# Mixer layers: where the convolution's layer norm, the key sums and the spread rows stand in TensorE's queue

## The chip, the core and the metric

One core of one Trainium2 chip runs the whole program. The metric is the device time of one execution in microseconds (us). Five engines work side by side, each through its own queue in order: TensorE (PE: matmuls, with PEld for its weight loads), VectorE (DVE), ScalarE (ACT), GpSimd (POOL) and SyncE (SP), which issues the DMA transfers. They wait for each other through semaphores.

## What is computed

A model of two layers (feed-forward, mixer, feed-forward) and one block of another kind, on 256 tokens of width 1024, in float32. The change touches the mixer, which runs once in each of the two layers. Cut to what matters:

```python
p = h @ mix_w_in[i]
qkv, z, beta_logit, a_logit, glu_in, gates = jnp.split(p, SPLITS, axis=-1)
y_a = gated_deltanet(qkv, z, beta_logit, a_logit, ...)
y_b = conformer_conv(glu_in, ...)
g_a, g_b = jnp.split(jax.nn.sigmoid(gates), 2, axis=-1)
y = (g_a * y_a + g_b * y_b) @ mix_w_out[i]
...
def conformer_conv(glu_in, pw1_b, dw_w, dw_b, ln_g, ln_b, w_o, b_o):
    a, gate = jnp.split(glu_in + pw1_b, 2, axis=-1)
    h = a * jax.nn.sigmoid(gate)
    h = causal_dwconv(h, dw_w) + dw_b
    h = jax.nn.silu(layernorm(h, ln_g, ln_b))
    return h @ w_o + b_o
```

The convolution has 31 taps. In `gated_deltanet`, q and k are divided by their norms over the 128 channels of each of 8 heads.

## The kernel before, in words

Channels lie on the 128 partitions and the 256 tokens along the free axis. The input projection of a mixer is cut into blocks of 256 output channels: 8 blocks for the GLU, 12 for q, k and v, 4 for z, 8 for the gates. Each block is 48 matmuls (three for each product of float32 parts split in a high and a low piece, lines 457 to 459), into one of three PSUM banks in turn. ACT copies a finished block out of its bank (`scalar_take_block`, line 523) and rounds the next weights (line 376). POOL makes the low part of the weights (line 413).

The order of every engine is the order in which its function is written, so nothing but the text of `tensor_mixer`, `scalar_mixer` and `vector_mixer` sets it. Beside the blocks stand these small pieces:

- **Key sums** (`tensor_key_sums`, line 1367): 16 matmuls of one output column each, the squared norms of 8 heads of k in 2 halves of the tokens, into bank 3. ACT makes the inverse norms of them (`scalar_key_norms`, lines 1420 and 1422), PE turns these into rows (`tensor_key_rows`, line 1374), and DVE uses them in `vector_key_norms` (lines 1495 to 1500) in the middle of its convolution taps.
- **Convolution taps** (`vector_conformer_taps`, lines 1127 and 1133): 31 taps on 8 tiles, on DVE, accumulated in banks 4 to 7. They fill DVE during the qkv, z and gate blocks.
- **Layer norm** of the convolution (`tensor_layernorm`, line 1148, 8 matmuls for the mean and 8 for the variance, both into bank 3). PE's mean waits for the last tap. Then ACT scales the mean (line 1158), DVE subtracts it (line 1180), ACT squares (line 1162), PE sums the squares, DVE makes the inverse variance (lines 1183 and 1185), ACT takes the root (line 1165), DVE scales (line 1188) and ACT applies SiLU (line 1169). The result is the operand of the four `cnv_o` blocks (line 366).
- **Decay rows and beta rows** (`tensor_head_rows`, line 1089, called by `tensor_decay_rows` and `tensor_beta_rows`): 4 matmuls each that spread one row of 8 heads over 128 partitions. The decay rows go to banks 4 and 5 and the beta rows to banks 6 and 7, where the taps were.
- **Query sums** (`tensor_head_sums`, line 1076, 8 matmuls): they wait for the squares of q, which ACT makes in `scalar_squares_of` (line 1414), and for bank 3.

After these follow the `cnv_o` blocks, with `tensor_delta_inputs` between them, and then the delta rule.

Of the kernel before, what the change touches and what calls it, by code (L numbers as in the profile page):

```python
# [14 lines left out]
P = 128  # L15
# [482 lines left out]
def tensor_mix_blocks(X, m, S, l, name, n, taken, entry=None):  # L498

    first = RING.first[name, l]  # L500
    for i in range(n):
        b = first + i
        high = mix_high(m, l, b - RING.first["glu", l])
        if entry and i == 0:
            tensor_entry_block(X, m, S, b, high, S.rest, entry)
        else:
            tensor_split_block(X, m, S, b, high, S.rest, m.split_x)
        X.free[b % BANKS] = [taken(i)]
        yield
# [23 lines left out]
def finish(steps):  # L533
    for _ in steps:
        pass
# [808 lines left out]
def tensor_head_rows(X, m, S, l, g, b0, row, what, taken):  # L1344

    for i in range(4):
        if i % 2 == 0:
            X.bank_free(b0 + i // 2)
        ins = spread_row(X, m, b0 + i // 2, i % 2, m.hrow[:, row, :], 8, 4 * g + i)
    S.delta_pe.by(ins, l, what, g)  # L1350
    X.free[b0] = X.free[b0 + 1] = taken
# [7 lines left out]
    X.free[b] = [S.delta_dve.at(l, "A", g, c)]  # L1359


def tensor_key_sums(X, m, S, l):
    X.pe.wait_ge(*S.qkv_silu.at(l, "kk"))
    X.bank_free(3)
    for h in range(8):
        for c in range(2):
            ins = X.tensor.matmul(m.bank[3][:, 8 * c + h:8 * c + h + 1], m.y[:, h, c * P:(c + 1) * P], m.ones[:, 0:1], start=True, stop=True)
    S.delta_pe.by(ins, l, "k_sums")


def tensor_key_rows(X, m, S, l):
    X.pe.wait_ge(*S.delta_act.at(l, "rk"))
    for c in range(2):
        ins = X.tensor.transpose(m.bank[3][0:8, NT + c * P:NT + (c + 1) * P], m.k_norm[:, c, 1, :], m.ident[:, :])
    S.delta_pe.by(ins, l, "rk_rows")
    X.free[3] = [S.delta_dve.at(l, "b_rows")]


def tensor_decay_rows(X, m, S, l, g):
    X.pe.wait_ge(*S.heads_dve.at(l, "G", 1))  # L1380
    tensor_head_rows(X, m, S, l, g, 4, 2, "G_rows", [S.delta_dve.at(l, "diff", g), S.delta_act.at(l, "q_decay", g)])
# [363 lines left out]
def tensor_mixer(X, m, S, l):  # L1745
    blocks = lambda name, n, taken, ready=(): tensor_mix_blocks(X, m, S, l, name, n, taken, ready)
    copied = lambda name: lambda i: S.out_act.at(RING.first[name, l] + i)
    for i, _ in enumerate(blocks("glu", 8, copied("glu"), ("mix", l))):
        if i == 0:
            tensor_head_scalars(X, m, S, l)  # L1750
    tensor_scalars_by_token(X, m, S, l)
    finish(blocks("qkv", 12, lambda i: S.tap.at(("gdn", l), 2, 2 * i + 1)))
    for i, _ in enumerate(blocks("z", 4, copied("z"))):
        if i == 1:
            tensor_key_sums(X, m, S, l)
        if i == 3:
            tensor_key_rows(X, m, S, l)
    norm = tensor_layernorm(X, m, S, l)
    for i, _ in enumerate(blocks("gates", 8, copied("gates"))):
        if i == 6:  # L1760
            next(norm)
    tensor_decay_rows(X, m, S, l, 0)
    tensor_beta_rows(X, m, S, l, 0)
    finish(norm)
    X.pe.wait_ge(*S.qkv_silu.at(l, "qq"))
    X.bank_free(3)
    tensor_head_sums(X, m, S.delta_pe, (l, "q_sums"), lambda i: m.spare[:, i, :], 8, 3)
    X.free[3] = [S.delta_dve.at(l, "q_sums")]
    early = tensor_delta_inputs(X, m, S, l)
    for _ in tensor_blocks(X, m, S, ("cnv_o", l), 4, m.proj[:, m.GLU_A:m.GLU_A + 8, :], S.out_dve, [S.ln_act.at(l, "silu", i) for i in range(4)]):  # L1770
        next(early)
    tensor_delta(X, m, S, l)
    for i in range(4):
        b = RING.first["gdn_o", l] + i
        tensor_split_block(X, m, S, b, out_high(m, i), S.low, m.split_x, split_at(S, ("o", l)) if i == 0 else ())
        X.free[b % BANKS] = [S.out_dve.at(b)]
    for bank in range(4, 8):
        X.bank_free(bank)
    for i in range(4):
        b, x = RING.first["mix_o", l] + i, m.split_merged  # L1780
        X.pe.wait_ge(*S.low.at(b, 1))
        X.pe.wait_ge(*S.x_low.at(("merged", l), i))
        tensor_token_block(X, m, S, b, wide(out_high(m, 4 + i)), wide(m.low[b % SLOTS]), lambda k: x.hi[:, 2 * i + k, :],
                           lambda k: x.lo[:, 2 * i + k, :], i == 0, i == 3, ("mix_o", l))


def scalar_mixer(X, m, S, l):
    first, proj = RING.first, m.proj
    n = iter(range(AHEAD, 99))

    def take(name, i, tile):
        scalar_mix_round(X, m, S, l, next(n))
        scalar_take_block(X, m, S, first[name, l] + i, proj[:, tile + 2 * i:tile + 2 * i + 2, :])

    for i in range(8):
        take("glu", i, m.GLU_A)
        if i == 0:
            scalar_head_scalars(X, m, S, l)
    scalar_scalars_by_token(X, m, S, l)
    scalar_glu(X, m, S, l)  # L1800
    for i in range(12):
        scalar_mix_round(X, m, S, l, next(n))
        scalar_centre_tap(X, m, S, l, i)
        if i == 6:
            scalar_delta_silu(X, m, S, l, 0)
        if i == 10:
            scalar_delta_silu(X, m, S, l, K_TILES)
            scalar_squares_of(X, m, S, l, K_TILES, "kk", m.y)
    for i in range(4):
        take("z", i, m.Z)  # L1810
        if i == 2:
            scalar_key_norms(X, m, S, l)
        if i == 3:
            scalar_delta_silu(X, m, S, l, V_TILES)
    norm = scalar_layernorm(X, m, S, l)
    for i in range(8):
        take("gates", i, m.GATES)
        if i == 1:
            Z = proj[:, m.Z:m.Z + 8, :]
            X.act.wait_ge(*S.out_act.at(first["z", l] + 3))  # L1820
            S.delta_act.by(X.scalar.activation(Z, Z, ACT.Silu), l, "z")
        if i == 6:
            next(norm)
    next(norm)
    scalar_squares_of(X, m, S, l, 0, "qq", m.spare)
    scalar_gate(X, m, S, l, 0)
    next(norm)
    scalar_delta_inputs(X, m, S, l)
    scalar_gate(X, m, S, l, 1)
    scalar_delta(X, m, S, l)  # L1830


def vector_mixer(X, m, S, l):
# [10 lines left out]
    finish(taps)  # L1844
    norm, early = vector_layernorm(X, m, S, l), vector_delta_inputs(X, m, S, l)
    next(norm)
    next(early)
    next(norm)
    next(early)
    w.wait_ge(*S.gate.at(l, 0))  # L1850
    for b in range(4):
        block = RING.first["cnv_o", l] + b
        w.wait_ge(*S.used.at(block))
        for i in range(2):
            t = 2 * b + i
            ins = v.scalar_tensor_tensor(out=proj[:, m.GATES + 8 + t, :], in0=m.bank[block % BANKS][:, i * NT:(i + 1) * NT],
                                         scalar=L.cols[:, 72 + t:73 + t], in1=proj[:, m.GATES + 8 + t, :], op0=ALU.add, op1=ALU.mult)
# [1361 lines left out]
```

## Time and profile before

| | us |
|---|---|
| median of 3 runs | 2582.01 |
| lowest, highest run | 2580.61, 2584.6 |
| the profiled execution, its own time | 2587.8 |
| its span from the first to the last instruction | 2586.4 |

The profiled execution is one run of its own, 5.8 us above the median; 1.4 us of its time lie outside the span. TensorE is busy for 87% of the span, VectorE for 68%, ScalarE for 38% and GpSimd for 31%. Starts in the rows are counted from the start of the span. A line of the timeline is one instruction or several alike (x16), with the start and the length in front. A matmul on float32 data leaves two records, so x16 there stands for 8 matmuls. The granted clock of TensorE is given as a share of the full 2.4 GHz; 0.50 is its other level, 1.2 GHz. The first layer's mixer does the work spoken of here from about 340 to 440 us, the second's from about 1118 to 1215 us.

### The profile page before, as it was taken

How to read it: one execution, taken by the hardware profiler on the slowest of the kernel's cores; microseconds unless marked ns; L12 is line 12 of the kernel's file. 1: busy time of each engine (PE TensorE's matmuls, PEld its weight loads, DVE VectorE, ACT ScalarE, POOL GpSimd, SP SyncE). 2: the span in 40 equal slices, each digit the busy share in tenths (PEclk: the TensorE clock that was granted, in tenths of full speed). 3: DMA queues.
4: the chain of work that ended last, by engine and by line, in shares of the span. 5: the costliest groups of instructions: out<-in, count | busy, mean ns of one | idle time of the engine just before them, and what ended most of it. 6: DMA issues, size and time to landing. Idle time of an engine off the chain costs nothing.

```text
span 2586.4 us, 34589 instructions
## 1 busy us (share of the span) xinstructions
PE 2248.1 (87%) x13852; PEld 1922.8 (74%) x13852; DVE 1754.6 (68%) x3284; ACT 987.0 (38%) x1585; POOL 808.1 (31%) x671
## 2 busy tenths in 40 slices
PE   8999999999999999999999999999999444444445
PEld 8999998999999999998999998888876111111112
DVE  6656893666556556894566555243549998899986
ACT  4436553554435435554445342352422111111111
POOL 1006871000000006871000000000027777777774
PEclk9999999999999999999999999999999677777767
DMA  7568983125555568983015555443369999999997
GB/s 241 192 163 158 176 175 116 34 77 188 188 183 176 180 174 147 182 173 124 33 62 186 183 192 163 132 142 118 109 231 394 419 419 419 418 420 419 419 419 321
DMA packets 316514, 560.31 MB, mean 217 GB/s; under 512 B 16312, under 2 KB 233410, under 8 KB 316354
## 3 DMA queue, kind: packets, MB, share of 16 engines
q1 hardware_dynamic: 242626, 289.63, 40.8%
q0 software_dynamic: 73728, 268.47, 25.6%
q8 instruction: 110, 1.80, 0.3%
q14 instruction: 50, 0.41, 0.0%
HBM read 557.00 MB, written 1.05 MB: 216 GB/s over the span
## 4 chain that ended last, share of the span: by engine, by line
PE 68%; DVE 12%; POOL 8%; DMA 6%; issue 3%; ACT 2%; SPq 0%; DVEq 0%; ACTq 0%; POOLq 0%
PE banks_to L923 11%; PE bank L457 7%; PE bank L458 7%; PE bank L459 7%; PE bank L366 6%; POOL proj L2798 5%; POOL weights L2798 3%; DMA proj<-in_peer_v,gdn_conv 3%; PE banks_and L366 3%; DVE banks_to L1127 3%; PE banks_and L457 3%; PE banks_and L458 3%; PE banks_and L459 3%; PE banks_to L1319 2%; DMA weights<-in_peer_v,gdn_conv 2%
## 5 line engine op out<-in xcount | busy, mean ns | idle before, releaser
L413 POOL TENSOR_TENSOR weights_low<-weights,weights_high 128x1024 fp32r<-128x1024 f32 x128 | 306.0, 2422 | 655.9 <-ACT weights_high L376 636.7
L459 PE MATMUL bank<-operand_hi,weights_low 128*128 128x256 f32 x1744 | 494.5, 284 | 0.0
L457 PE MATMUL bank<-operand_hi,weights_high 128*128 128x256 f32 x1728 | 490.8, 284 | 0.3 <-DVE gdn_conv L1212 0.2
L458 PE MATMUL bank<-operand_lo,weights_high 128*128 128x256 f32 x1728 | 489.7, 283 | 0.0
L376 ACT CAST weights_high<-weights 128x1024 fp32r<-128x1024 f32 x392 | 386.4, 1044 | 0.7 <-DMA weights<-in_ffn_w_in 0.4
L449 DVE TENSOR_TENSOR weights_low<-weights,weights_high 128x1024 fp32r<-128x1024 f32 x264 | 308.3, 1222 | 93.8 <-ACT weights_high L376 93.8
L459 PEld LDWEIGHTS bank<-operand_hi,weights_low 128*128 128x128 f32 x1744 | 333.2, 191 | 0.0
L457 PEld LDWEIGHTS bank<-operand_hi,weights_high 128*128 128x128 f32 x1728 | 329.5, 191 | 3.0 <-issue 0.8
L458 PEld LDWEIGHTS bank<-operand_lo,weights_high 128*128 128x128 f32 x1728 | 328.1, 190 | 1.2
L459 PE MATMUL banks_and<-operand_hi,weights_low 128*128 128x256 f32 x720 | 203.7, 283 | 0.0
L457 PE MATMUL banks_and<-operand_hi,weights_high 128*128 128x256 f32 x704 | 199.0, 283 | 0.3
L458 PE MATMUL banks_and<-operand_lo,weights_high 128*128 128x256 f32 x704 | 198.6, 282 | 0.0
L2807 DVE CUSTOM_DVE_ANT_0 proj<-proj,banks_to 128x1024 f32<-128x1024 f32 x156 | 188.4, 1213 | 1.6 <-DMA proj<-in_peer_u,gdn_conv 1.4
L2872 ACT ACTIVATE gdn_conv<-gdn_conv 128x8 f32<-128x8 f32 x32 | 6.7, 210 | 473.9 <-DVE gdn_conv L2807 473.9
L1127 DVE SCALAR_TENSOR_TENSOR banks_to<-proj,cnv_dw_cols,banks_to 128x254 f32<-128x254 f32 (+28 forms) x464 | 181.6, 486 | 0.0
L2798 POOL DMA_INDIRECT proj<-in_peer_u,gdn_conv x156 | 146.9, 942 | 70.1 <-issue 40.6
L2147 POOL TENSOR_TENSOR proj<-proj 128x512 f32<-128x512 f32 x4 | 5.9, 1489 | 485.6 <-ACT proj L2418 485.6
L2900 PE MATMUL banks_to<-proj,branch 128*128 128x512 f32 x128 | 76.0, 748 | 89.0 <-DMA proj<-in_peer_v,gdn_conv 89.0
L2900 PE MATMUL bank<-proj,branch 128*128 128x512 f32 x136 | 75.7, 710 | 75.8 <-DMA proj<-in_peer_v,gdn_conv 75.8
L2798 POOL DMA_INDIRECT proj<-in_peer_v,gdn_conv x133 | 126.9, 954 | 40.6 <-issue 38.7
L459 PEld LDWEIGHTS banks_and<-operand_hi,weights_low 128*128 128x128 f32 x720 | 136.9, 190 | 0.0
L457 PEld LDWEIGHTS banks_and<-operand_hi,weights_high 128*128 128x128 f32 x704 | 133.3, 189 | 1.1 <-DVE gdn_conv L1212 0.7
(568 smaller groups left out, 4698.9 us busy)
## 6 DMA issues: line engine op xcount, KB each, us to landing
weights<-in_ffn_w_in SPq DMA_DIRECT2D x88, 1024.0 KB, 5.1
weights<-in_mix_w_in SPq DMA_DIRECT2D x64, 1024.0 KB, 13.2
weights<-in_ffn_w_out SPq DMA_DIRECT2D x44, 1024.0 KB, 5.0
weights<-in_w_in SPq DMA_DIRECT2D x24, 1024.0 KB, 5.4
weights<-in_cnv_w_o SPq DMA_DIRECT2D x8, 1024.0 KB, 6.2
weights<-in_gdn_w_o SPq DMA_DIRECT2D x8, 1024.0 KB, 5.1
weights<-in_mix_w_out SPq DMA_DIRECT2D x8, 1024.0 KB, 5.1
proj<-in_peer_w_q SPq DMA_DIRECT2D x5, 1024.0 KB, 10.5
```

The source lines that it names most:

```text
L366: ins = t.matmul(out, raw[:, k, q * P:(q + 1) * P], x[:, k, :], start=(k == 0), stop=(k == KT - 1))
L376: S.high.by(X.scalar.copy(halves(high)[q], halves(m.raw[b % SLOTS])[q]), b, q)
L413: S.rest.by(X.gpsimd.tensor_tensor(halves(m.low[b % SLOTS])[q], halves(m.raw[b % SLOTS])[q], halves(mix_high(m, l, i))[q].bitcast(F32), AL ...
L449: S.low.by(X.vector.tensor_tensor(halves(m.low[b % SLOTS])[q], halves(m.raw[b % SLOTS])[q], halves(ffn_high(m, stage, i))[q].bitcast(F32), ...
L457: t.matmul(out, w_hi, x_hi, start=start, stop=False, skip_group_check=skip)
L458: t.matmul(out, w_hi, x_lo, start=False, stop=False, skip_group_check=skip)
L459: return t.matmul(out, w_lo, x_hi, start=False, stop=stop, skip_group_check=skip)
L923: ins = X.tensor.matmul(y_part(m, h, d), x(k)[:, at], w[:, k, d * 512:d * 512 + 512], start=start and k == 0 and n == 0, stop=last and k = ...
L1127: ins = v.scalar_tensor_tensor(out=acc(c)[:, s:NT], in0=glu(c)[:, 0:NT - s], scalar=weight(k, c), in1=acc(c)[:, s:NT], op0=ALU.mult, op1=A ...
L2798: landed[r % len(homes)].by(X.gpsimd.indirect_dma_start(out=home, out_offset=None, in_=table, in_offset=at), r)
L2807: S.dotted.by(X.vector.tensor_tensor_reduce(out=u, in0=u, in1=K.h_tok[:, n // HEADS, :], scale=1.0, scalar=0.0, op0=ALU.mult, op1=ALU.add, ...
L2900: ins = t.matmul(pe_sum(m, half)[c][:, :], K.diag[p][:, s, :], K.v[r % len(K.v)][0][:, c * 512:c * 512 + 512], start=(i == first and s == ...
```

## The change

The key sums are issued in two groups of 8 matmuls, the first behind the second z block and the other behind the third; before, all 16 stood behind the second. The mean of the layer norm is issued behind the sixth gate block (before: the seventh), and the four decay rows and the variance behind the seventh gate block (before: behind the eighth, the variance after both kinds of rows). The beta rows stay behind the eighth, and the query sums follow them. ACT does its parts of the layer norm at the matching places in its own order: the scaled mean and the squares behind the copy of gate block six, and root and SiLU behind the copy of gate block seven, ahead of the copy of block eight and the squares of q. DVE runs its two parts of the layer norm directly one after the other and makes the decay differences (`vector_diff`, line 1452) after them. No computation is added or removed.

```diff
-def tensor_key_sums(X, m, S, l):
-    X.pe.wait_ge(*S.qkv_silu.at(l, "kk"))
-    X.bank_free(3)
+def tensor_key_sums(X, m, S, l, c):
+    if c == 0:
+        X.pe.wait_ge(*S.qkv_silu.at(l, "kk"))
+        X.bank_free(3)
     for h in range(8):
-        for c in range(2):
-            ins = X.tensor.matmul(m.bank[3][:, 8 * c + h:8 * c + h + 1], m.y[:, h, c * P:(c + 1) * P], m.ones[:, 0:1], start=True, stop=True)
-    S.delta_pe.by(ins, l, "k_sums")
+        ins = X.tensor.matmul(m.bank[3][:, 8 * c + h:8 * c + h + 1], m.y[:, h, c * P:(c + 1) * P], m.ones[:, 0:1], start=True, stop=True)
+    if c == 1:
+        S.delta_pe.by(ins, l, "k_sums")
...
     for i, _ in enumerate(blocks("z", 4, copied("z"))):
-        if i == 1:
-            tensor_key_sums(X, m, S, l)
+        if i in (1, 2):
+            tensor_key_sums(X, m, S, l, i - 1)
...
     for i, _ in enumerate(blocks("gates", 8, copied("gates"))):
+        if i == 5:
+            next(norm)
         if i == 6:
+            tensor_decay_rows(X, m, S, l, 0)
             next(norm)
-    tensor_decay_rows(X, m, S, l, 0)
     tensor_beta_rows(X, m, S, l, 0)
-    finish(norm)
...
+        if i == 5:
+            next(norm)
+            next(norm)
         if i == 6:
             next(norm)
-    next(norm)
     scalar_squares_of(X, m, S, l, 0, "qq", m.spare)
     scalar_gate(X, m, S, l, 0)
-    next(norm)
     scalar_delta_inputs(X, m, S, l)
...
     next(norm)
+    next(norm)
     next(early)
-    next(norm)
     next(early)
```

TensorE's queue at the end of the second z block of the first layer, before. The rows at lines 457 to 459 are block matmuls, `weights_high_58` belongs to the third z block:

```order
L459 MATMUL bank<-operand_hi,weights_low_49 128x256
L1367 MATMUL banks_and<-ones,branch 128x1 x16
L457 MATMUL bank<-operand_hi,weights_high_58 128x256
...
L459 MATMUL banks_and<-operand_hi,weights_low_51 128x256
L1374 MATMUL banks_and<-ident,k_norms 8x128 x2
```

The same place in the changed kernel:

```order
L459 MATMUL bank<-operand_hi,weights_low_49 128x256
L1367 MATMUL banks_and<-ones,branch 128x1 x8
L457 MATMUL bank<-operand_hi,weights_high_58 128x256
...
L459 MATMUL bank<-operand_hi,weights_low_50 128x256
L1367 MATMUL banks_and<-ones,branch 128x1 x8
L457 MATMUL banks_and<-operand_hi,weights_high_59 128x256
```

Half of the key sums moved behind the third z block.

TensorE's queue around the last two gate blocks of the first layer, before. `weights_low_52` ends gate block seven, `weights_high_58` begins block eight, `proj,weights` is the first `cnv_o` block:

```order
L459 MATMUL bank<-operand_hi,weights_low_52 128x256
L1148 MATMUL banks_and<-proj,ones 128x256 x8
L457 MATMUL bank<-operand_hi,weights_high_58 128x256
...
L459 MATMUL bank<-operand_hi,weights_low_53 128x256
L1089 MATMUL banks_to<-head_rows,row_pickers 128x256 x8
L1148 MATMUL banks_and<-proj,ones 128x256 x8
L1076 MATMUL banks_and<-spare,onehot_columns 8x256 x8
L366 MATMUL banks_and<-proj,weights 128x256 x16
```

The changed kernel from the end of gate block six (`weights_low_51`) on:

```order
L459 MATMUL banks_and<-operand_hi,weights_low_51 128x256
L1148 MATMUL banks_and<-proj,ones 128x256 x8
L457 MATMUL bank<-operand_hi,weights_high_57 128x256
...
L459 MATMUL bank<-operand_hi,weights_low_52 128x256
L1089 MATMUL banks_to<-head_rows,row_pickers 128x256 x4
L1148 MATMUL banks_and<-proj,ones 128x256 x8
L457 MATMUL bank<-operand_hi,weights_high_58 128x256
...
L459 MATMUL bank<-operand_hi,weights_low_53 128x256
L1089 MATMUL banks_to<-head_rows,row_pickers 128x256 x4
L1076 MATMUL banks_and<-spare,onehot_columns 8x256 x8
L366 MATMUL banks_and<-proj,weights 128x256 x16
```

Both sums of the layer norm moved ahead by one gate block, the decay rows went with the variance, and the query sums now stand straight behind the beta rows.

ScalarE's queue from the copy of gate block seven on, before (line 1414 is the square of q, line 1428 the sigmoid of half of the gates):

```order
L523 COPY proj<-bank 128x512
L1158 ACTIVATE stat<-banks_and 128x256
L523 COPY proj<-bank 128x512
L1162 ACTIVATE proj<-proj 128x1024 x2
L1414 ACTIVATE spare<-gdn_conv 128x2048
L1428 ACT_TABLE_LOAD
L1428 ACTIVATE proj<-proj 128x2048
L1165 ACT_TABLE_LOAD
L1165 ACTIVATE stat<-stat 128x256
L1169 ACT_TABLE_LOAD
L1169 ACTIVATE proj<-proj,param_cols 128x256 x8
L1436 ACT_TABLE_LOAD
```

In the changed kernel, from the copy of block six on (line 1415 is the former 1414, line 1429 the former 1428):

```order
L523 COPY proj<-banks_and 128x512
L1158 ACTIVATE stat<-banks_and 128x256
L1162 ACTIVATE proj<-proj 128x1024 x2
L523 COPY proj<-bank 128x512
L1165 ACT_TABLE_LOAD
L1165 ACTIVATE stat<-stat 128x256
L1169 ACT_TABLE_LOAD
L1169 ACTIVATE proj<-proj,param_cols 128x256 x8
L523 COPY proj<-bank 128x512
L1415 ACTIVATE spare<-gdn_conv 128x2048
L1429 ACT_TABLE_LOAD
L1429 ACTIVATE proj<-proj 128x2048
```

The square of q, which stood ahead of root and SiLU, now stands behind them and behind the copy of block eight.

## Rows read from the trace of the kernel before

**Rows 1.** The page, part 2: granted TensorE clock in 40 slices of the span.

```profile
PEclk9999999999999999999999999999999677777767
```

**Rows 2.** TensorE's waits: waiting line, releaser; us in total, times, longest.

```profile
PE banks_and L1076 <- DVE stat L1183: 1.2, 2, 0.6
PE bank L366 <- ACT proj L1169: 1.0, 1, 1.0
```

**Rows 3.** Busy time by stretch; the last three numbers: granted clock, DMA share, GB/s.

```profile
344.50:348.60 4.10, 4.10 (x35) 4.10 (x33) 4.10 (x12) 2.48 (x3) 4.10 (x3) 0.84 0.94 217
348.60:354.10 5.50, 5.50 (x27) 5.50 (x28) 5.50 (x16) 0.00 (x0) 2.36 (x2) 0.50 0.74 242
...
415.80:421.10 5.30, 5.25 (x17) 4.04 (x16) 0.79 (x6) 5.11 (x4) 0.00 (x0) 0.70 0.16 55
421.10:426.30 5.20, 3.62 (x17) 1.41 (x17) 4.68 (x5) 2.94 (x5) 0.00 (x0) 1.00 0.00 0
433.60:435.60 2.00, 2.00 (x10) 1.42 (x9) 1.47 (x3) 0.00 (x0) 0.00 (x0) 1.00 0.26 52
...
1195.10:1201.50 6.40, 6.40 (x17) 4.90 (x16) 0.26 (x2) 4.58 (x4) 0.00 (x0) 0.57 0.04 12
```

**Rows 4.** Timeline of TensorE, key sums and key rows, first layer.

```profile
344.47 4.25 PE L1367 MATMUL banks_and<-ones,branch 128*128 128x1 f32 x32
...
362.55 0.38 PE L1374 MATMUL banks_and<-ident,k_norms 128*8 128x128 f32 x2
```

**Rows 5.** Timeline of TensorE, end of the gate blocks, both layers.

```profile
397.07 0.28 PE L457 MATMUL bank<-operand_hi,weights_high 128*128 128x256 f32 x1
...
402.78 3.61 PE L1148 MATMUL banks_and<-proj,ones 128*128 128x256 f32 x16
...
412.04 3.80 PE L1089 MATMUL banks_to<-head_rows,row_pickers 8*128 8x256 f32 x16
415.77 5.28 PE L1148 MATMUL banks_and<-proj,ones 128*128 128x256 f32 x16
421.66 3.61 PE L1076 MATMUL banks_and<-spare,onehot_columns 128*8 128x256 f32 x16 [0.61 <-DVE stat L1183]
426.30 0.89 PE L366 MATMUL banks_and<-proj,weights 128*128 128x256 f32 x3 [1.03 <-ACT proj L1169]
...
1175.85 0.28 PE L457 MATMUL banks_and<-operand_hi,weights_high 128*128 128x256 f32 x1
...
1195.08 6.44 PE L1148 MATMUL banks_and<-proj,ones 128*128 128x256 f32 x16
...
1206.77 1.59 PE L366 MATMUL bank<-proj,weights 128*128 128x256 f32 x6 [1.03 <-ACT proj L1169]
```

**Rows 6.** Timeline of VectorE: last tap of both layers, the subtraction of the mean.

```profile
390.71 3.20 DVE L1133 SCALAR_TENSOR_TENSOR proj<-proj,cnv_dw_cols,banks_to 128x256 f32<-128x256 f32 x8
406.85 2.36 DVE L1180 TENSOR_TENSOR proj<-proj,stat 128x1024 f32<-128x1024 f32 x2 [12.95 <-ACT stat L1158]
...
1171.76 3.21 DVE L1133 SCALAR_TENSOR_TENSOR proj<-proj,cnv_dw_cols,banks_to 128x256 f32<-128x256 f32 x8
```

**Rows 7.** Timeline of ScalarE, first layer.

```profile
412.15 0.58 ACT L523 COPY proj<-bank 128x512 f32<-128x512 f32 x1 [5.33 <-PE bank L459]
...
414.53 1.90 ACT L1414 ACTIVATE spare<-gdn_conv 128x2048 f32<-128x2048 f32 x1
...
425.06 4.04 ACT L1169 ACTIVATE proj<-proj,param_cols 128x256 f32<-128x256 f32 x8
```

**Rows 8.** Timelines of GpSimd (four low parts in a row) and VectorE (line 1498), both layers.

```profile
367.57 9.54 POOL L413 TENSOR_TENSOR weights_low<-weights,weights_high 128x1024 fp32r<-128x1024 f32 x4 [1.05 <-ACT weights_high L376]
369.93 0.18 DVE L1498 TENSOR_TENSOR token_cols<-token_cols,k_norms 128x8 f32<-128x8 f32 x1
...
1146.36 9.51 POOL L413 TENSOR_TENSOR weights_low<-weights,weights_high 128x1024 fp32r<-128x1024 f32 x4 [1.07 <-ACT weights_high L376]
1148.73 2.43 DVE L1498 TENSOR_TENSOR token_cols<-token_cols,k_norms 128x8 f32<-128x8 f32 x1
```

## The prediction

> **What bounds the kernel now.** I read the page's clock line first, then TensorE's waits, then the two mixer stretches in the timelines. In the first three quarters of the span the granted clock is nine tenths or more in every slice [rows 1], and TensorE is nearly always at work: in the places that the change touches it waits only 0.6 us per layer for the variance to be read and 1.0 us for the first SiLU [rows 2, 5]. So in these stages time can be won from TensorE in two ways only, by removing its few waits or by keeping its clock up. The second is the larger. From 344.5 us the 16 one-column matmuls of the key sums run, and the clock falls: 0.84 over the stretch, then 0.50 for 5.5 us of ordinary block matmuls [rows 3]. The same happens, smaller, around the spread rows: the variance that follows them takes 5.28 us in the first layer and 6.44 us in the second, where the mean, the same 8 matmuls, takes 3.61 [rows 5], at a clock of 0.70 and 0.57 [rows 3]. Both layers show both falls. Four spread rows alone (433.6 to 435.6 us) leave the clock at 1.00 [rows 3].
>
> **Part 1, key sums in two groups.** From the start of the key sums to the key rows pass 362.55 - 344.47 = 18.1 us [rows 4]: 16 sums and two blocks. A block at full clock takes 402.78 - 397.07 = 5.71 us [rows 5]. The sums' 4.1 us at a mean clock of 0.84 [rows 3] are 3.45 us at full clock. Without the fall the stretch is 3.45 + 2 x 5.71 = 14.9 us, and I add 0.2 us for one more change between the two kinds of matmul, an estimate from the first of the block's matmuls that is longer than the rest. The gain is 18.1 - 15.1 = 3.0 us, the same in the second layer. Will 8 sums (about 1.7 us) keep the clock up? No row has 8 of them alone. The nearest is the 2.0 us of four spread rows at clock 1.00; the other bound is a fall as now, no gain at all. I take the first. ACT gets the last key sum some 3 us earlier than now, since the block before it no longer runs at half clock, so nothing is late there.
>
> **But VectorE is the next bound.** The mean needs the last tap. It ends at 390.71 + 3.20 = 393.91 us in the first layer and at 1171.76 + 3.21 = 1174.97 in the second [rows 6]. Gate block six ends at 397.07 and 1175.85 [rows 5], and with 3.0 us gained at 394.1 and 1172.85. Moreover the time of the taps is not fixed: line 1498 on DVE, a product of two small tiles in SBUF, took 0.18 us in the first layer, where it began as one of POOL's four products ended, and 2.43 us in the second, where it lasted until another ended [rows 8]. POOL's work follows the block copies, so it now lies 3.1 us earlier against the taps. Its products are 2.38 us apart (9.54 / 4). In the first layer one now ends at 367.57 + 2.38 = 369.95, just as the line begins; moved by 3.1 us the ends lie at 364.5, 366.9, 369.2 and 371.6, so the line waits for the last of these and takes about 1.6 us (1.45 more). In the second layer the ends move to 1148.0 and 1150.4, so it also takes about 1.6 us (0.8 less). The last taps then end at 395.4 and 1174.15. So the mean starts at about 395.4 instead of 397.07, 1.65 us earlier, and at 1174.15 against 1175.85, 1.7 us earlier. Bounds: 0 to 3.0 us in each layer. The Trainium skill, "SBUF — State Buffer", section "SBUF: two separate sides", says that GpSimd and a VectorE operation with two inputs in SBUF take turns on a shared pair of ports, a whole instruction at a time. By that rule, the trace agrees with its 2.43 us beside 0.18 us.
>
> **Part 2, from the mean to the first cnv_o block.** Before, from the end of gate block six to the first `cnv_o` matmul pass 426.30 - 397.07 = 29.2 us, and 1206.77 - 1175.85 = 30.9 us [rows 5]. Now count from the start of the mean, 0.
> - TensorE: mean 3.3 (as 402.78 to the next matmul before its 3.61 us are over), gate block seven to 9.3 (5.71 and a first matmul that is longer), four decay rows, half of 3.80, to 11.2, variance to 14.8, gate block eight to 20.2, four beta rows to 22.1.
> - The squares for the variance are ready in time: the mean is scaled at about 4.1, DVE subtracts in 2.36 us [rows 6], and ACT squares behind it until about 7.5, well ahead of 11.2.
> - ACT: before, from the variance's end at 421.05 to the end of SiLU, 425.06 + 4.04 = 429.10, pass 8.05 us [rows 5, 7]. So SiLU ends at 14.8 + 8.05 = 22.85. Only then follow the copy of gate block eight (0.48 until the next, out of its 0.58) and the squares of q, 1.90 us [rows 7]: 25.25.
> - The query sums, which now stand next in TensorE's queue behind the beta rows, need those squares. Before, these were ready 5 us early (414.53 + 1.90 = 416.43 against 421.66). Now TensorE stands still from 22.1 to 25.3. Behind the waiting matmuls are queued all the `cnv_o` blocks; nothing else is ready to cover it.
> - Query sums 3.6, first `cnv_o` block at 28.9. SiLU is long done, and so that wait of 1.0 us is gone, and the one of 0.6 us too. 29.2 - 28.9 = 0.3 us gained in the first layer and 30.9 - 28.9 = 2.0 in the second, where the variance had been slower.
>
> **The clock in this stretch.** Beta rows and standing still make 25.3 - 20.2 = 5.1 us in which TensorE does little. The rows of before have 3.80 us of spread rows with a fall each time, and 2.0 us without one [rows 3, 5]. 5.1 is nearer to the first, so I expect a fall in both layers, and half clock over parts of the query sums and of the first `cnv_o` block. Price from rows at either level: 5.28 - 3.61 = 1.7 us in one layer, 6.44 - 3.61 = 2.8 in the other, and 3.0 at the key sums. Some of it falls into the standing still, where it costs nothing. Bounds 0 and 3.4, twice the first of these; I take 2.0 us per layer. That the array's clock is at half rate after a wait for another engine is also what the Trainium skill says, "TensorE: Matmul & The Clock Gate", section "HAM oscillation — how this bites in real kernels"; it counts waits, where this trace shows a fall under rows and sums that keep the queue full. By that section alone the split of the key sums would bring nothing, since no wait stands there, which is one of the rivals below.
>
> **Moved, without a price.** DVE's decay differences come after the scaling and before the end of the query sums, in time it spends waiting now. The gate sigmoid and the decayed queries on ACT come some 3 us before they are first needed instead of 6. No transfer is added; the `cnv_o` weights are asked for by blocks that end earlier. From the first `cnv_o` block on everything follows as before.
>
> **Sum.** First layer 1.65 + 0.3 - 2.0 = -0.05, so nothing; second 1.7 + 2.0 - 2.0 = 1.7. Together about 1.7 us less than the profiled execution's 2587.8, that is 2586.1 in a profile, and in the median of runs 2582.0 - 1.7 = 2580.3. The difference is taken over to the median unchanged, though the profiled run itself lies 5.8 us above it. What a measurement of this kernel can tell from no change is about 0.2%, 5.2 us. So the forecast is no change that can be measured.
>
> **Rivals.**
> - *The clock holds behind the beta rows.* Then 2 x 2.0 us are not paid: gain 5.7 us, 2576.3. If the taps also meet POOL well, 0.8 us more each, near 2574.5. For it: four spread rows alone never lower the clock. Against it: 3.2 us of standing still come on top. Chance 0.17.
> - *The squares of q and the clock cost more than is won, slower.* The mechanism is the wait for line 1414 behind SiLU. If half clock begins just as the query sums start, they and the first `cnv_o` block pay the upper bound of 3.4 us, and VectorE's taps end no earlier than 397.07 and 1175.85, so nothing is won ahead of the mean: 0.3 + 2.0 - 6.8 = -4.5 us, 2586.5. It decides from the point where both layers lose more than 2.8 us there. For it: DVE has only 3 us in hand in the first layer and under 1 in the second. Chance 0.13.
> - *The key sums lower the clock all the same* (the change doesn't do what it says). Two groups, each with half clock behind it: nothing is won ahead of the mean, or something lost; with 2.3 - 4.0 us for the rest 2583.7. Chance 0.10; the row of 2.0 us at clock 1.00 speaks against it.
> - *Forecast*, 0.60: between 2577.5 and 2583, since each fall costs from 1.2 to 2.8 us and each start of the mean may be 1.4 us off.
>
> **Chances and range.** Faster by over 0.2% is the better half of the first rival and a little of the forecast's edge: 0.17. Slower by over 0.2% is the tail of the second: 0.07. Within 0.2%: 0.76. The range reaches to 2575.5, most of the first rival, and 2585.5, most of the second and third; this also takes in that later falls of the clock, as behind the delta rule, may come out 1.7 us longer or shorter.
>
> **What the profile after would show.** Right: the clock at 1.00 over the z blocks; a wait of TensorE for DVE's last tap at line 1148 of 1 to 2 us in both layers; a wait at line 1076 of about 3 us for ACT's line 1415 in both; clock under 1.00 over the query sums; 28.9 us plus the fall's price from the mean to the first `cnv_o` matmul. Wrong: no wait at line 1076 (then ACT is earlier than I count), or a clock below 1.00 behind the key sums, or a stretch from the key sums to the mean that is shorter by the full 3.0 us.

## The result, and the profile after

| | before | changed |
|---|---|---|
| median, us | 2584.13 (12 runs) | 2592.68 (12 runs) |
| lowest, highest | 2580.61, 2587.1 | 2586.86, 2594.51 |
| profiled execution, its own time | 2587.8 | 2587.95 |
| its span | 2586.4 | 2586.7 |

The ratio of the changed kernel to the one before is 1.003, with a 95% interval from 1.0021 to 1.0038: slower by about 8 us, where 2580.3 was forecast. The profile alone would mislead here. Its execution is one of the quicker ones of the changed kernel: of the 12 runs three lie at 2586.9 to 2587.6 and nine at 2591.4 to 2594.5, and the profiled run, 2587.95, belongs near the first. I therefore took a second trace of the same kernel in the study below.

The page, part 2, of the changed kernel (beside [rows 1]):

```profile
PEclk9999999999999999999999999999999767777767
```

TensorE's waits in the changed kernel; waiting line, releaser, us in total, times, longest (beside [rows 2]):

```profile
PE banks_and L1076 <- ACT spare L1415: 5.5, 2, 2.8
PE banks_and L1148 <- DVE proj L1133: 5.2, 2, 3.7
```

Both rows of [rows 2] are gone. In their place TensorE waits 2.8 us in each layer for ScalarE's squares of q, and up to 3.7 us for VectorE's last tap.

Stretches of the changed kernel (columns as in [rows 3]). The first four are the two groups of key sums and the blocks behind them, the next the mean of the first layer, then beta rows with the wait, then the query sums, and last the same two in the second layer (mean, query sums):

```profile
344.20:346.00 1.80, 1.80 (x19) 1.80 (x18) 1.80 (x6) 1.61 (x3) 1.80 (x2) 1.00 0.86 156
346.00:351.70 5.70, 5.70 (x50) 5.70 (x50) 5.70 (x16) 0.86 (x1) 4.75 (x2) 1.00 0.93 295
351.70:353.50 1.80, 1.80 (x19) 1.80 (x18) 1.80 (x6) 1.60 (x2) 0.00 (x0) 1.00 0.58 163
353.50:359.20 5.70, 5.70 (x50) 5.68 (x50) 5.70 (x17) 3.94 (x6) 2.60 (x2) 1.00 0.82 185
...
397.60:403.00 5.40, 5.40 (x18) 4.45 (x19) 0.00 (x0) 0.00 (x0) 0.00 (x0) 0.68 0.13 46
419.90:424.60 4.70, 2.00 (x9) 1.40 (x8) 3.61 (x14) 4.70 (x7) 0.00 (x0) 0.76 0.66 223
424.60:430.50 5.90, 5.84 (x17) 1.85 (x17) 0.00 (x0) 5.84 (x10) 0.00 (x0) 0.61 0.00 0
...
1178.30:1182.00 3.70, 3.70 (x18) 3.29 (x19) 0.00 (x0) 0.00 (x0) 0.00 (x0) 1.00 0.79 271
1203.60:1209.00 5.40, 5.35 (x17) 1.85 (x18) 0.01 (x1) 5.34 (x9) 0.00 (x0) 0.68 0.01 2
```

The clock holds at 1.00 through the key sums, where it was 0.84 and 0.50 [rows 3]. It now falls in two other places: under the mean of the first layer, which comes behind a wait of 3.7 us, and under the query sums of both layers.

Timeline of TensorE, key sums and key rows of the first layer (beside [rows 4]), then the end of the gate blocks in both layers (beside [rows 5]):

```profile
344.19 1.84 PE L1367 MATMUL banks_and<-ones,branch 128*128 128x1 f32 x16
351.69 1.84 PE L1367 MATMUL banks_and<-ones,branch 128*128 128x1 f32 x16
359.19 0.38 PE L1375 MATMUL banks_and<-ident,k_norms 128*8 128x128 f32 x2
...
397.58 5.41 PE L1148 MATMUL banks_and<-proj,ones 128*128 128x256 f32 x16 [3.71 <-DVE proj L1133]
419.91 1.99 PE L1089 MATMUL banks_to<-head_rows,row_pickers 8*128 8x256 f32 x8
424.66 5.85 PE L1076 MATMUL banks_and<-spare,onehot_columns 128*8 128x256 f32 x16 [2.76 <-ACT spare L1415]
430.44 0.92 PE L366 MATMUL banks_and<-proj,weights 128*128 128x256 f32 x3
...
1178.25 3.72 PE L1148 MATMUL banks_and<-proj,ones 128*128 128x256 f32 x16 [1.44 <-DVE proj L1133]
1203.65 5.31 PE L1076 MATMUL banks_and<-spare,onehot_columns 128*8 128x256 f32 x16 [2.76 <-ACT spare L1415]
1208.89 1.35 PE L366 MATMUL bank<-proj,weights 128*128 128x256 f32 x5
```

The query sums take 5.85 and 5.31 us; they took 3.61 [rows 5]. From the key sums to the key rows pass 359.19 - 344.19 = 15.0 us, 3.1 less than before.

Timeline of VectorE in the changed kernel, key norms and last tap, first layer (beside [rows 6, 8]; lines 1496 and 1499 are the former 1495 and 1498):

```profile
369.52 1.84 DVE L1496 SCALAR_TENSOR_TENSOR k_norms<-k_norms,token_cols 128x16 f32<-128x16 f32 x1
371.29 2.43 DVE L1499 TENSOR_TENSOR token_cols<-token_cols,k_norms 128x8 f32<-128x8 f32 x1
...
394.32 3.21 DVE L1133 SCALAR_TENSOR_TENSOR proj<-proj,cnv_dw_cols,banks_to 128x256 f32<-128x256 f32 x8
```

GpSimd in the changed kernel at the same time:

```profile
356.60 4.75 POOL L413 TENSOR_TENSOR weights_low<-weights,weights_high 128x1024 fp32r<-128x1024 f32 x2 [5.86 <-ACT weights_high L376]
364.21 9.48 POOL L413 TENSOR_TENSOR weights_low<-weights,weights_high 128x1024 fp32r<-128x1024 f32 x4 [2.86 <-ACT weights_high L376]
```

Two small products of VectorE, not one, end only as a product of GpSimd ends. Line 1496 ends at 371.3, where GpSimd's third product ends (364.21 + 3 x 2.37), and line 1499 at 373.7, where the fourth ends. Together they take 4.2 us.

### The profile page after: what moved, and what is told of

It reads as the page before. It is cut to its first block, busy times and chain, and to the rows that moved or that the text cites. A ratio compares the mean times of both kernels' runs of the same rounds, so it can differ in the third digit from the quotient of the medians.

```text
span 2586.7 us, 34589 instructions
## 1 busy us (share of the span) xinstructions
PE 2241.1 (87%) x13852; PEld 1913.5 (74%) x13852; DVE 1757.7 (68%) x3284; ACT 987.3 (38%) x1585; POOL 807.3 (31%) x671
## 4 chain that ended last, share of the span: by engine, by line
PE 63%; DVE 16%; POOL 9%; DMA 6%; issue 3%; ACT 2%; SPq 0%; DVEq 0%; POOLq 0%; ACTq 0%
PE banks_to L923 11%; DVE banks_to L1127 7%; PE bank L457 6%; PE bank L458 6%; PE bank L459 6%; PE bank L366 6%; POOL proj L2801 5%; POOL weights L2801 3%; DMA weights<-in_peer_v,gdn_conv 3%; PE banks_and L366 3%; PE banks_to L1319 2%; PE banks_and L457 2%; PE banks_and L458 2%; PE banks_and L459 2%; DVE gdn_conv L1212 2%
## 5 line engine op out<-in xcount | busy, mean ns | idle before, releaser
L2150 POOL TENSOR_TENSOR proj<-proj 128x512 f32<-128x512 f32 x4 | 5.9, 1495 | 485.7 <-ACT proj L2421 485.7
## 6 DMA issues: line engine op xcount, KB each, us to landing
proj<-in_peer_w_q SPq DMA_DIRECT2D x5, 1024.0 KB, 10.5
```

## The experiments

Nine runs are told here, eight of them of new kernels. Theory A: the loss is TensorE's wait for the squares of q and the fall of its clock behind it. Theory B: the loss is VectorE's small products, held up by GpSimd's; they make the last tap late, TensorE waits ahead of the mean, and its clock falls. Theory C: the split of the key sums costs. All times are medians, and a gain over the changed kernel is counted from its 2592.41 us in the first group. The kernel before, run beside them, had 2584.94 us in the first group of four, 2584.51 in the second, 2584.84 for the last one.

| kernel | median, us | ratio to before, 95% interval |
|---|---|---|
| changed, again | 2592.41 | 1.0029 (1.0019 to 1.0040) |
| squares of q early | 2582.44 | 0.9992 (0.9983 to 1.0001) |
| key sums split only | 2580.27 | 0.9982 (0.9973 to 0.9991) |
| layer norm and rows moved only | 2587.98 | 1.0012 (1.0003 to 1.0021) |
| key norms sooner | 2582.05 | 0.9989 (0.9980 to 0.9998) |
| both mended | 2572.37 | 0.9950 (0.9937 to 0.9964) |
| mean behind the seventh block | 2571.59 | 0.9947 (0.9934 to 0.9961) |
| wait filled | 2588.18 | 1.0011 (1.0002 to 1.0020) |
| before, key norms sooner | 2584.92 | 0.9997 (0.9988 to 1.0006) |

### The changed kernel again

> The changed kernel once more, for a second trace of it and times on the same chip as the others. Theory A (TensorE stands still for the squares of q, and its clock falls behind that) and theory B (VectorE's taps end late because its small products meet GpSimd's, TensorE stands still ahead of the mean, and its clock falls behind that) both expect about 2592 us here. By A the wait at line 1076 is 2.8 us in both layers again, since nothing in it depends on chance. By B the wait at line 1148 differs from the 3.7 and 1.4 us of the first trace, since it hangs on where GpSimd's products lie, and a time near 2587 goes with short waits, one near 2593 with long ones.

It had 2592.41 us (8 runs from 2587.51 to 2595.53), and the traced execution 2590.83. Timeline of VectorE and TensorE in its second layer:

```profile
1123.13 1.84 PE L1367 MATMUL banks_and<-ones,branch 128*128 128x1 f32 x16
...
1148.53 1.77 DVE L1496 SCALAR_TENSOR_TENSOR k_norms<-k_norms,token_cols 128x16 f32<-128x16 f32 x1
1150.23 2.45 DVE L1499 TENSOR_TENSOR token_cols<-token_cols,k_norms 128x8 f32<-128x8 f32 x1
...
1176.54 5.41 PE L1148 MATMUL banks_and<-proj,ones 128*128 128x256 f32 x16 [3.74 <-DVE proj L1133]
1203.62 6.11 PE L1076 MATMUL banks_and<-spare,onehot_columns 128*8 128x256 f32 x16 [2.77 <-ACT spare L1415]
1209.66 0.70 PE L366 MATMUL bank<-proj,weights 128*128 128x256 f32 x2
```

In the first trace of the changed kernel the second layer's line 1499 took 0.15 us, and TensorE waited 1.44 us and lost no clock in the mean. Here it took 2.45, TensorE waited 3.74 us, and the mean took 5.41 us. The first layer had 3.73 us of wait and a mean of 5.25 us. The wait for the squares is 2.8 us in both layers of both traces. That is what both theories said of it. Between the two traces a second small product that slips through is worth 2.3 us of wait and 1.7 us of clock. These 4.0 us are about the distance between the runs near 2587 and those near 2592, so this may be what parts them; with one trace of each kind it is not shown.

### Squares of q early

```diff
+            scalar_squares_of(X, m, S, l, 0, "qq", m.y)
         if i == 6:
             next(norm)
-    scalar_squares_of(X, m, S, l, 0, "qq", m.spare)
...
-    tensor_head_sums(X, m, S.delta_pe, (l, "q_sums"), lambda i: m.spare[:, i, :], 8, 3)
+    tensor_head_sums(X, m, S.delta_pe, (l, "q_sums"), lambda i: m.y[:, i, :], 8, 3)
```

The old tile shares its memory with the low part of the blocks' operand, so the squares can't be written there while gate blocks still run. Another tile makes them free to move.

> The changed kernel with the squares of q made behind the two squares of the layer norm, ahead of root and SiLU, and written into another tile (the one that held the squares of k), because the old one is still read by the gate blocks. A: the wait of 2.8 us at line 1076 is gone in both layers and no fall of the clock follows; from the end of the last gate block to the first cnv_o block pass 5.6 us instead of 10.5, so the kernel is 9 to 10 us faster than the changed one, near 2583, level with the kernel before or better. B: the wait at line 1148 and its fall remain, so about half of that, 2587 to 2588. If the clock falls behind the beta rows even without a wait, the gain is the 2 x 2.8 us of waits alone, 2587.

2582.44 us, 10.0 less than the changed kernel beside it. Its timeline of TensorE, first layer:

```profile
419.19 1.99 PE L1089 MATMUL banks_to<-head_rows,row_pickers 8*128 8x256 f32 x8
421.11 3.62 PE L1076 MATMUL banks_and<-branch,onehot_columns 128*8 128x256 f32 x16
424.66 1.56 PE L366 MATMUL banks_and<-proj,weights 128*128 128x256 f32 x6
```

From the beta rows to the first `cnv_o` block pass 5.5 us, where it was 10.5. Its waits at line 1148, 3.7 and 1.45 us, remained. A holds: the late squares cost 10 us, which is more than the whole loss of 7.5 us beside it, since other parts of the change gain.

### Key sums split only

The kernel before with the first part of the change alone (the functions of the key sums and the loop over z blocks as in the diff above).

> The kernel before with nothing but the key sums in two groups. A and B alike: the clock stays at 1.00 over the z blocks, 3 us are gained in each layer ahead of the mean, VectorE is not the bound there (the mean still stands behind gate block seven, which gives it 5.7 us more), so 2578, 6 us below the kernel before. A third theory, C, that splitting costs (two falls, or late key norms): 2584 or more. The small products on VectorE may still meet GpSimd's, but TensorE has no wait at line 1148.

2580.27 us, 4.7 less than before; 6 were expected. C falls. The clock is 1.00 over the whole stretch of the key sums in both layers (the first is shown), and the old fall around the spread rows is still there:

```profile
343.70:358.70 15.00, 15.00 (x130) 15.00 (x129) 15.00 (x41) 8.01 (x10) 9.15 (x5) 1.00 0.88 220
411.90:417.30 5.40, 5.33 (x17) 4.11 (x16) 0.90 (x6) 5.19 (x4) 0.00 (x0) 0.70 0.13 44
```

### Layer norm and rows moved only

```diff
-        if i in (1, 2):
-            tensor_key_sums(X, m, S, l, i - 1)
+        if i == 1:
+            tensor_key_sums(X, m, S, l, 0)
+            tensor_key_sums(X, m, S, l, 1)
```

on the changed kernel.

> The changed kernel with the key sums together again behind the second z block, so only the layer norm and the rows are moved. A: the wait of 2.8 us at line 1076 and the fall behind it remain, the gain ahead of the mean is gone, so 2593 or above, slower than the kernel before by 8 us. B: the mean comes 3 us later against the taps and waits little (0 to 1.5 us), so the loss is only that of the query sums, 2586 to 2589.

2587.98 us, 3.0 more than before. The number lies in B's range and not in A's, but the trace shows A's mechanism at full size: no wait at all at line 1148, 2.76 us at line 1076 in both layers, and query sums of 6.52 us in the second:

```profile
1192.47 1.99 PE L1089 MATMUL banks_to<-head_rows,row_pickers 8*128 8x256 f32 x8
1197.22 6.52 PE L1076 MATMUL banks_and<-spare,onehot_columns 128*8 128x256 f32 x16 [2.76 <-ACT spare L1415]
```

A's figure of 8 us forgot what the moved norm gives back (no fall under the variance, no wait for SiLU). So the two parts of the change, alone -4.7 and +3.0 us, together give +7.5: the 9 us between -1.7 and +7.5 come only when both are there. The split makes TensorE early enough to wait for VectorE, and it does a second thing: GpSimd's work follows the block copies and moves with them against VectorE's small products. In this trace the two products took 0.19 and 0.18 us in the first layer and 0.95 and 0.15 us in the second, so they were hardly held up. It is the trace of the quickest of the 11 runs (2584.95 us, 3.0 us under the median); that the slower ones had no wait at line 1148 either is not shown.

### Key norms sooner

```diff
-    finish(islice(taps, 64))
+    finish(islice(taps, 44))
     vector_key_norms(X, m, S, l)
```

> The changed kernel with VectorE's key norms (the two small products and the row behind them) 20 taps sooner, at about 362 us, where the traces show GpSimd idle for 2.9 us. Theory B (the small products wait for GpSimd's, the last tap comes late, TensorE stands still ahead of the mean for 1.4 to 3.7 us and its clock falls): the two products take 0.2 us each, the wait at line 1148 is 0 to 0.3 us in both layers, no half clock behind it, and the kernel is 7 to 9 us faster than the changed one, near 2584. Theory A (the squares of q alone): nothing gained, 2592. A and B are not exclusive: with the squares early alone 10 us were gained.

2582.05 us, 10.4 less than the changed kernel (9.9 when each is set against the kernel before beside it). Its timeline of VectorE, GpSimd and TensorE, first layer:

```profile
362.62 0.16 DVE L1496 SCALAR_TENSOR_TENSOR k_norms<-k_norms,token_cols 128x16 f32<-128x16 f32 x1
362.70 0.15 DVE L1499 TENSOR_TENSOR token_cols<-token_cols,k_norms 128x8 f32<-128x8 f32 x1
...
364.60 2.40 POOL L413 TENSOR_TENSOR weights_low<-weights,weights_high 128x1024 fp32r<-128x1024 f32 x1 [2.84 <-ACT weights_high L376]
...
394.10 3.72 PE L1148 MATMUL banks_and<-proj,ones 128*128 128x256 f32 x16
```

The products take 0.16 and 0.15 us in GpSimd's pause, the mean has no wait and no fall, in both layers. B holds, for somewhat more than the 7 to 9 us that were expected of it.

### Both mended

The two edits above together.

> The changed kernel with both: squares of q early into another tile, key norms 20 taps sooner. If the two waits and their falls of the clock are the whole loss, TensorE has no wait from the key sums to the first cnv_o block and the clock stays at 1.00 there: 2592.5 - 10 - 8 = 2574 to 2576, 9 to 11 us below the kernel before. If something else in the moved layer norm costs, it is above 2579.

2572.37 us, 20 below the changed kernel (10.0 + 10.4) and 12.1 below the kernel before. The two causes add up and nothing of the loss is left over; the time is even 1.6 us under the range that was expected. One thing was not as expected: the clock was not 1.00 throughout. Timeline of TensorE, first and then second layer, and stretches of the first:

```profile
402.41 1.99 PE L1089 MATMUL banks_to<-head_rows,row_pickers 8*128 8x256 f32 x8
404.33 5.41 PE L1148 MATMUL banks_and<-proj,ones 128*128 128x256 f32 x16
...
1175.04 1.99 PE L1089 MATMUL banks_to<-head_rows,row_pickers 8*128 8x256 f32 x8
1176.96 3.72 PE L1148 MATMUL banks_and<-proj,ones 128*128 128x256 f32 x16
```

```profile
402.40:404.40 2.00, 2.00 (x10) 1.48 (x9) 0.00 (x0) 1.94 (x3) 0.00 (x0) 1.00 0.22 77
404.40:409.70 5.30, 5.30 (x18) 4.35 (x19) 0.00 (x0) 0.01 (x1) 0.00 (x0) 0.68 0.49 169
```

Four decay rows alone were followed by half clock in one layer and not in the other.

### Mean behind the seventh block

```diff
     for i, _ in enumerate(blocks("gates", 8, copied("gates"))):
-        if i == 5:
-            next(norm)
         if i == 6:
-            tensor_decay_rows(X, m, S, l, 0)
             next(norm)
+            tensor_decay_rows(X, m, S, l, 0)
+    next(norm)
     tensor_beta_rows(X, m, S, l, 0)
```

with the squares of q early, and ScalarE's parts of the norm moved alike. The key norms stay where they were.

> Squares of q early as above, key norms left in their old place, but the mean behind gate block seven again with the decay rows behind it, the variance and the beta rows behind block eight. VectorE has 5.7 us more for its taps, so the last tap isn't waited for even if both small products wait. Four rows never stand beside four others, so no fall of the clock. By this reading it is level with the one that has both mended, 2574 to 2577. If a wait for the first SiLU shows at line 366 (variance to SiLU 5 us, beta rows and query sums 5.5 us between), it is under 0.5 us.

2571.59 us, 12.9 us below before and 2.4 us under the expected range. It has the lowest median of the study, but it can't be told from the last kernel. Second layer, VectorE and TensorE:

```profile
1142.88 1.75 DVE L1496 SCALAR_TENSOR_TENSOR k_norms<-k_norms,token_cols 128x16 f32<-128x16 f32 x1
1144.56 2.43 DVE L1499 TENSOR_TENSOR token_cols<-token_cols,k_norms 128x8 f32<-128x8 f32 x1
1167.61 3.20 DVE L1133 SCALAR_TENSOR_TENSOR proj<-proj,cnv_dw_cols,banks_to 128x256 f32<-128x256 f32 x8
...
1172.70 3.62 PE L1148 MATMUL banks_and<-proj,ones 128*128 128x256 f32 x16
```

Both products wait their 4.2 us, the last tap ends at 1170.8, and it costs nothing, since the mean starts only at 1172.7. A small wait came up elsewhere: the four rows behind the first `cnv_o` block wait 0.83 us for ScalarE (line 1439, just behind its decayed queries). In the first layer the clock was 0.51 over the 2.4 us behind these rows, in the second it stayed at 1.00.

### The wait filled

```diff
     tensor_beta_rows(X, m, S, l, 0)
+    tensor_keep_going(X, m, 11, 3)
     X.pe.wait_ge(*S.qkv_silu.at(l, "qq"))
```

on the changed kernel: 11 matmuls whose results nobody reads.

> The changed kernel with 11 idle matmuls of 128 columns (2.8 us, results unused) between the beta rows and the query sums, so TensorE works where it stood still. The wait itself remains (it is ACT that is late), only the fall of the clock can go. If the fall costs what the traces show (query sums 5.3 to 5.9 us instead of 3.6), 1.7 to 3 us are gained in each layer: 2586 to 2589. If standing still is all there is, 2592.

2588.18 us, 4.2 less than the changed kernel. Timeline of TensorE, first layer:

```profile
418.84 1.99 PE L1089 MATMUL banks_to<-head_rows,row_pickers 8*128 8x256 f32 x8
420.76 2.72 PE L807 MATMUL banks_and<-ones 128*128 128x128 f32 x22
423.59 3.62 PE L1076 MATMUL banks_and<-spare,onehot_columns 128*8 128x256 f32 x16
```

The squares come as late as ever, but the query sums take 3.62 us again. So of the 10 us that the late squares cost, 4.2 are the clock (3.8 when each kernel is set against the one before beside it), and 2 x 2.76 = 5.5 are standing still, 9.7 in sum.

### The kernel before, key norms sooner

The same one-line edit on the kernel before.

> The kernel before with nothing but VectorE's key norms 20 taps sooner. In the kernel before the last tap ends 3.2 us (first layer) and 0.9 us (second) ahead of the end of gate block six, and the mean comes only behind block seven, 5.7 us later, so TensorE never waits for the taps. If B names the cost rightly (late taps cost only where the mean stands behind block six), nothing changes here: 2584 to 2585, a ratio of 1.000 within 0.001, unless the key rows, which come behind the third z block, are waited for by VectorE, which is not on the path. If the small products cost by themselves, for instance by holding up GpSimd's low parts, it is 2 us or more faster.

2584.92 us beside 2584.84, a ratio of 0.9997 (0.9988 to 1.0006): nothing, as B expects. Its timeline of GpSimd and VectorE, first layer:

```profile
360.76 4.78 POOL L413 TENSOR_TENSOR weights_low<-weights,weights_high 128x1024 fp32r<-128x1024 f32 x2 [10.78 <-ACT weights_high L376]
361.50 1.69 DVE L1495 SCALAR_TENSOR_TENSOR k_norms<-k_norms,token_cols 128x16 f32<-128x16 f32 x1
363.12 0.15 DVE L1498 TENSOR_TENSOR token_cols<-token_cols,k_norms 128x8 f32<-128x8 f32 x1
```

Here GpSimd is at work at 361.5 us, and the first product takes 1.69 us, until GpSimd's first product ends (360.76 + 2.39 = 363.15). In the kernel with the key norms sooner the same product stood behind the same number of taps, met GpSimd's pause and took 0.16 us. So it is GpSimd's work that holds it up, and not its place among the taps. Against the key sums the last tap ends 1.5 us later in the first layer than in the kernel before and 0.8 us sooner in the second; neither is felt, since the mean stands behind block seven.

## Why the prediction was wrong

**Right, point by point.** The key sums: 3.0 us to be gained ahead of the key rows, 3.1 measured, clock 1.00. The order of what is late next: VectorE's last tap at line 1148 and ScalarE's squares at line 1076, both named. The wait for the squares was forecast at 3.2 us and was 2.76 or 2.77 in every trace that has it. The fall of the clock behind it came in both layers of both traces of the changed kernel. Its price was put at 2.0 us; the query sums were longer by 2.2 and 1.7 us in the first trace (5.85 and 5.31 beside 3.61), by 1.7 and 2.5 in the second, and filling the wait gave 4.2 us for both layers. From the start of the mean to the first `cnv_o` block 28.9 + 2.0 = 30.9 us were forecast; 1208.89 - 1178.25 = 30.6 came where the mean itself kept its clock.

**The step that failed** is the sentence that line 1498 takes "about 1.6 us" in both layers and the last taps end "at 395.4 and 1174.15", so the mean starts 1.65 and 1.7 us earlier. From the start of the key sums to the mean that makes 50.9 us in either layer, against 52.6 before (402.78 less the 5.71 of a block, less 344.47). Measured were 53.4 us in the first layer (397.58 - 344.19) and 51.1 in the second (1178.25 - 1127.13); in the second trace it was 53.4 in both. The wait at line 1148, forecast at 1 to 2 us, was 3.7 us in three of the four layers.

The term was mis-sized for two reasons. First, I priced one small product, the one that showed 2.43 us. There are two with both inputs in SBUF, lines 1495 and 1498. In the profile of before the first was short in both layers (0.23 and 0.22 us in its timeline), and I took it to be harmless; moved against GpSimd's work it took 1.8 us, and as it was let through at the end of a GpSimd product, the next product had just begun and held up the second for 2.4 more. Second, I gave the wait ahead of the mean no price for the clock. I weighed standing still of 3.2 us behind rows and not of 3.7 us ahead of the mean, and there the mean took 5.25 and 5.41 us instead of 3.7 (6.63 once, in the kernel with the wait filled).

What that is worth: where both products wait, the mean starts 2.5 us later than forecast and is itself about 1.7 us longer, 4.2 us per layer. In the second trace both layers have it. There the two stretches from the key sums (343.18 and 1123.13) to the first `cnv_o` block (428.76 and 1209.66) take 85.6 and 86.5 us, against 81.8 each by the forecast: 8.5 us in sum. The kernel with the key norms sooner agrees: taking the whole wait and its fall away gave 10.4 us, of which the forecast had already counted 2.7 (3.0 less 1.65 and 3.0 less 1.7), so 7.7 were missing.

The changed kernel's 2592.4 us lie 12.1 us above the forecast of 2580.3. Of these, 2.9 us have nothing to do with the change: the forecast started from 2582.0, the median of 3 runs, and the kernel before had 2584.9 over 30 runs beside the changed one. The change itself was forecast at -1.7 us and measured at +7.5, a gap of 9.2, and the 8.5 us above are nearly all of it. The rest is under 1 us, less than these medians can tell. A smaller point is hidden in it: the split was to gain 6 us and gained 4.7 alone.

The single traces must not be subtracted as wholes, for they differ further on as well. About 120 us behind the start of the `cnv_o` blocks, behind the delta rule, the clock falls in both layers of the trace of before, only in the first layer of the first trace of the changed kernel, and only in the second layer of its second trace. From the first `cnv_o` block of the first layer to the key sums of the second pass 696.7 us with this fall and 694.4 without it, in the two traces of the changed kernel. No run was made on what sets it.

**The rivals.** "The squares of q and the clock cost more than is won" had the right sign and half of the mechanism, at 2586.5 and with 0.13. It already held that nothing is won ahead of the mean; it lacked the second half, a fall of the clock there as well, which is in no rival. That the key sums would lower the clock all the same fell. That the clock would hold behind the beta rows fell too, and the row that spoke for it, four spread rows at clock 1.00, was a weak one, as the first layer of the kernel with both mended shows. The range of 2575.5 to 2585.5 let VectorE be late by at most the gain of the key sums, as if a wait could only cancel a gain.

## What to carry to other kernels

When a change makes the bounding engine earlier, list what the next engine does ahead of the meeting point and ask how far each of its operations can stretch, not how long it was in one trace; the two parts of this change were -4.7 and +3.0 us alone and +7.5 together. A wait put into TensorE's queue costs its length and then some of the clock, here 5.5 us of waiting and 4.2 of clock in two layers, so price both for every wait that long; the two waits of 1.4 us ahead of the mean cost no clock. Before moving a step forward, look what keeps it from moving further: a shared tile held the squares of q, and with another tile, and the mean left one block later, the same idea is 12.9 us faster than before instead of 8 slower.

## What the runs showed of the hardware

Two small VectorE products on SBUF operands, back to back while GpSimd works without a pause, can take 1.8 and 2.4 us where alone they take 0.16 and 0.15. Over the traces of this case both were held up in eight layers, and in seven the first was held up (0.95 to 1.82 us) and the second slipped through in 0.15 us. What decides between the two is not shown. In the second layer of the kernel before the first was free (0.22 us) and the second took 2.43 us. The taps around them, which read PSUM for one operand, kept their pace: 32 of them took 11.96 us ahead of the held product of the first trace, with GpSimd partly at work, and 17 behind it 6.30, which is 0.37 us each both times.

At the end of the gate blocks, eight spread rows (3.7 to 4.6 us of work on 8 partitions) were followed by half clock in all six cases traced, and four rows alone, 2 us, in one, the first layer of the kernel with both mended (0.68 over the next 5.3 us). Four rows with a wait of 2.8 us behind them were followed by half clock in all eight cases. Two groups of 8 one-column matmuls, 1.84 us each, never were; one group of 16, during which the clock fell, was followed by half clock in all six cases.
